# Recurrence stage of a hybrid decoder step: preparing a head pair on VectorE alone, decay factor in the exponentials, an own buffer, loads of factors moved

## The chip, the cores and the metric

The program runs on one core of a Trainium2 chip. Its time is the device time of one execution in microseconds (us). The engines are TensorE (PE in the profile, PEld for its weight loads), VectorE (DVE), ScalarE (ACT), GpSimd (POOL) and SyncE (SP). DMAs are issued here by SyncE and ScalarE, each in the order of its own instructions.

## The reference, cut to what matters

The reference is one step of a two-layer decoder on 512 prompt tokens and 8 samples of 8 new tokens. Each layer has a feed-forward block, three parallel branches (short convolution, RWKV-7 recurrence, differential attention) that gates merge, and another feed-forward block. The change touches the RWKV-7 branch, with 8 heads of width 64:

```python
w_log = -jax.nn.softplus(-(w0 + jnp.tanh(w_lo) @ w_up).astype(f32)) - 0.5
decay = jnp.exp(-jnp.exp(w_log))
a = jax.nn.sigmoid(a0 + a_lo @ a_up)
g = jax.nn.sigmoid(g_lo) @ g_up
kk = heads(k * k_k).astype(f32)
kk = kk * lax.rsqrt(jnp.maximum(jnp.sum(kk * kk, axis=-1, keepdims=True), 1e-24))
k = k * (1 + (a - 1) * k_a)
...
def step(S, inp):
    r_t, w_t, k_t, v_t, a_t, b_t = inp
    sa = jnp.einsum('bhvk,bhk->bhv', S, a_t)
    S = S * w_t[:, :, None, :] + sa[..., None] * b_t[:, :, None, :] + v_t[..., None] * k_t[:, :, None, :]
    return S, jnp.einsum('bhvk,bhk->bhv', S, r_t)
...
bonus = (jnp.sum(rh * kh * r_k, axis=-1, keepdims=True) * vh).reshape(B, T, D_B)
out = (yn.astype(z.dtype) + bonus) * g
```

Here `a_t` is -kk and `b_t` is kk times `a`. The log of the decay is exp(-0.5) times a sigmoid, with a minus sign; the kernel calls that factor `cmul`.

## The kernel before, in words

The kernel is written engine by engine, and each engine runs its own list in order. Semaphores count finished steps: `wait(engine, "name", p)` waits for the step of that name in turn `p`, `own` for all earlier steps of the same engine, and `did` counts a step. Every product of the dense stages is made of three matmuls, with operands split into a high and a low part.

The method `recurrence` is one stage. It runs once per layer, over `CB` = 4 head pairs (two heads of 64 on the 128 partitions). The 576 tokens (512 of the prompt, 64 of the samples) are `NW` = 9 windows of `W` = 64, taken in `NG` = 3 groups of `GW` = 3. One pair passes through these parts:

- Preparation. TensorE makes the sum of squares of `kk`, then the low-rank products for the decay, for `a` and for the gate `gg`, with the weights in `wa` and `gup`, and then fills its time with 16 steps (`filling`) of a gate projection that another stage needs. ScalarE makes the decay (`lw`), `a`, the root `sq`, and the exponentials `pin`, `pinv`, `pprev` of the running sum `cum` of the log decays. VectorE multiplies `lw` by `cmul`, scans it, and makes with GpSimd the operands `kp`, `AR` (two halves), `Kb`, `Bb`, and `tmp`, the `rkr` product from which TensorE makes the bonus.
- Gram products and turned tokens. For each window TensorE makes the Gram products of `Kb` and `Bb` with `AR` and turns three operands; VectorE masks the Gram matrix into `GM`, and ScalarE copies the turned tokens into `TM`.
- Inversion. From `GM` GpSimd makes, group by group, the first `TT` (a level mask, then the unit matrix added) and `Lm`. TensorE turns `TT`, ScalarE copies that into `T`, and five levels of products, copies and additions follow. Ahead of the first `T` copy ScalarE issues two loads of sample states into `Bb`.
- Scan over the eight prompt windows, one state after another, with a filling step here and there.
- Tail. ScalarE copies the final state into `so` and issues two stores of it; TensorE turns the sample states, ScalarE copies them to `Kb`, TensorE makes the from-states product, and ScalarE copies that into `so` again once the stores have landed. A last window, the norm of the outputs, and the new sample states follow. The next pair begins with TensorE waiting for `finals`.

At the start of the stage SyncE loads five tables and then the weights of the filling, while ScalarE stores the shift rows and then issues the three loads of the low-rank factors of the first pair. Those of the next pair ScalarE issues after `gg`, ahead of the exponentials. The lines that hold the copy of the turned states are these:

```python
                    Qt.wait(act, "from_states", p)
                    act.wait_ge(store, p * 64 + 96)
                    At.own(act)
                    At.did(act.activation(so[:], D[0][:, 0, 0:W], ACT.Copy), "from_states")
```

## Time and profile before

| | |
|---|---|
| median of 3 runs | 3939.77 us |
| the runs | 3939.8, 3939.77, 3931.22 us |
| the profiled execution | 3931.14 us |
| its span, first to last instruction | 3929.3 us |
| TensorE busy | 3617.9 us (92%) |
| VectorE, ScalarE, GpSimd busy | 1668.7, 1187.2, 368.0 us |
| mean granted TensorE clock | 0.954 of full speed |

The recurrence stage of layer 0 lies between 1044.8 and 1398.2 us of the span, that of layer 1 between 2970.0 and 3325.0. A granted clock of 1.00 is 2.4 GHz; the other level is 1.2 GHz, and a mean between them says that a stretch had some of both. Idle time in brackets is that of the engine just before the instruction, and the name behind the arrow is what ended it.

### The profile page before, as it was taken

The numbers are of one execution on the slowest core, as the hardware profiler recorded it, in microseconds if no ns is written. First come the engines' busy times: TensorE is split into PE (matmuls) and PEld (weight loads), VectorE is DVE, ScalarE is ACT, GpSimd is POOL, SyncE is SP. The second block draws the span as 40 slices with busy tenths as digits, with TensorE's granted clock in tenths as the row PEclk, the third lists the DMA queues.
The fourth block names the chain that finished last, engine by engine and source line by source line (L and its number), as shares of the span: only waits on it lengthen the run. The fifth ranks groups of instructions, "written<-read, shape, count | busy, mean of one in ns | idle before, by whom it ended". The sixth has DMA issues, their size and how long they took to land. (4 is left out here: it accounts for less than half of the span.)

```text
span 3929.3 us, 80618 instructions
## 1 busy us (share of the span) xinstructions
PE 3617.9 (92%) x32872; PEld 3406.8 (87%) x32872; DVE 1668.7 (42%) x2427; ACT 1187.2 (30%) x1857; POOL 368.0 (9%) x577
## 2 busy tenths in 40 slices
PE   6999899878899989999999998987888998999997
PEld 6999898756887779999999998986587777999997
DVE  4434523523544455434444344244244444644344
ACT  3222322333333333222332222233323333332222
POOL 0000003300133300000000000033002332000000
PEclk9999999978999989999999999998889999999998
DMA  2222233273211043222222322334621111522222
GB/s 84 74 87 82 73 100 107 91 262 101 62 43 34 27 157 90 84 80 83 77 86 76 90 75 70 104 113 145 230 75 39 43 34 59 156 81 79 86 76 71
DMA packets 524926, 352.76 MB, mean 90 GB/s; under 512 B 33314, under 2 KB 474572, under 8 KB 523954
## 3 DMA queue, kind: packets, MB, share of 16 engines
q1 hardware_dynamic: 503214, 342.64, 28.3%
q10 hardware_dynamic: 21508, 7.28, 0.8%
q8 instruction: 143, 2.34, 0.2%
q14 instruction: 61, 0.50, 0.0%
HBM read 321.34 MB, written 28.51 MB: 89 GB/s over the span
## 5 line engine op out<-in xcount | busy, mean ns | idle before, releaser
L660 PE MATMUL dense<-h_hi,whi 128*128 128x288 f32 x4032 | 1201.5, 298 | 35.5 <-DVE h_lo L378 17.0
L661 PE MATMUL dense<-h_lo,whi 128*128 128x288 f32 x4032 | 1193.9, 296 | 0.0
L662 PE MATMUL dense<-h_hi,wlo 128*128 128x288 f32 x4032 | 1189.7, 295 | 0.0
L644 DVE TENSOR_TENSOR wlo<-raw,whi 128x1024 fp32r<-128x1024 f32 (+1 forms) x444 | 518.0, 1167 | 1192.9 <-ACT whi L640 1192.8
L640 ACT ACTIVATE whi<-raw 128x1024 fp32r<-128x1024 f32 (+1 forms) x444 | 450.6, 1015 | 1200.2 <-PE dense L662 1137.5
L660 PEld LDWEIGHTS dense<-h_hi,whi 128*128 128x128 f32 x4032 | 759.7, 188 | 41.2 <-issue 22.7
L662 PEld LDWEIGHTS dense<-h_hi,wlo 128*128 128x128 f32 x4032 | 763.8, 189 | 0.0
L661 PEld LDWEIGHTS dense<-h_lo,whi 128*128 128x128 f32 x4032 | 761.5, 189 | 0.2
L660 PE MATMUL dense<-ffn_a_hi,whi 128*128 128x288 f32 x1408 | 416.8, 296 | 0.0
L661 PE MATMUL dense<-ffn_a_lo,whi 128*128 128x288 f32 x1408 | 415.4, 295 | 0.0
L662 PE MATMUL dense<-ffn_a_hi,wlo 128*128 128x288 f32 x1408 | 413.9, 294 | 0.0
L692 PE MATMUL dense<-h_hi,whi 128*128 128x288 f32 x768 | 262.1, 341 | 10.3 <-DVE wlo L678 10.3
L662 PEld LDWEIGHTS dense<-ffn_a_hi,wlo 128*128 128x128 f32 x1408 | 265.2, 188 | 0.0
L661 PEld LDWEIGHTS dense<-ffn_a_lo,whi 128*128 128x128 f32 x1408 | 264.3, 188 | 0.0
L660 PEld LDWEIGHTS dense<-ffn_a_hi,whi 128*128 128x128 f32 x1408 | 263.8, 187 | 0.0
L693 PE MATMUL dense<-h_lo,whi 128*128 128x288 f32 x768 | 230.3, 300 | 0.0
L694 PE MATMUL dense<-h_hi,wlo 128*128 128x288 f32 x768 | 229.7, 299 | 0.0
L630 POOL MEMSET junk<- 128x1 f32 x79 | 3.2, 98 | 2194.7 <-POOLq L623 2194.7
L692 PEld LDWEIGHTS dense<-h_hi,whi 128*128 128x128 f32 x768 | 147.8, 192 | 33.2 <-issue 18.4
L693 PEld LDWEIGHTS dense<-h_lo,whi 128*128 128x128 f32 x768 | 148.6, 193 | 4.0 <-issue 1.4
L694 PEld LDWEIGHTS dense<-h_hi,wlo 128*128 128x128 f32 x768 | 148.2, 193 | 0.0
L660 PE MATMUL dense<-y_hi,whi 128*128 128x288 f32 x384 | 118.5, 309 | 29.7 <-DVE y_lo L487 21.4
(331 smaller groups left out, 4868.7 us busy)
## 6 DMA issues: line engine op xcount, KB each, us to landing
raw<-in_w_in_dram SPq DMA_DIRECT2D x124, 512.0 KB, 3.9
raw<-in_ffn_w_gate_dram SPq DMA_DIRECT2D x88, 512.0 KB, 3.8
raw<-in_ffn_w_up_dram SPq DMA_DIRECT2D x88, 512.0 KB, 3.7
page<-in_cache_v_dram SPq DMA_DIRECT2D x128, 256.0 KB, 5.5
raw<-in_ffn_w_down_dram SPq DMA_DIRECT2D x64, 384.0 KB, 3.1
page<-in_cache_k_dram SPq DMA_DIRECT2D x96, 256.0 KB, 4.1
raw<-in_ffn_w_down_dram SPq DMA_DIRECT2D x64, 320.0 KB, 2.8
merge_gate<-gates_scratch SPq DMA_DIRECT2D x16, 864.0 KB, 5.2
```

The lines of the kernel that those rows point to most:

```text
L630: pool.memset(self.junk[:, i:i + 1], 0.0).then_inc(s, n)
L640: act.activation(self.whi[s][:, 0:n, :], self.raw[s][:, 0:n, :], ACT.Copy).then_inc(self.w_hi, 1)
L644: dve.tensor_tensor(self.wlo[s][:, 0:n, :], self.raw[s][:, 0:n, :], self.whi[s][:, 0:n, :].bitcast(F32), ALU.subtract)\
L660: pe.matmul(o, w_hi, hi[:, c, t], start=(first and c == 0), stop=False)
L661: pe.matmul(o, w_hi, lo[:, c, t], start=False, stop=False)
L662: mm = pe.matmul(o, w_lo, hi[:, c, t], start=False, stop=(last and c == chunks - 1))
L692: pe.matmul(o, w_hi, self.h_hi[:, c, t], start=(c == 0), stop=False)
L693: pe.matmul(o, w_hi, self.h_lo[:, c, t], start=False, stop=False)
L694: mm = pe.matmul(o, w_lo, self.h_hi[:, c, t], start=False, stop=(c == KD - 1))
```

## The change

Six things change, all within `recurrence`.

1. The multiplication of `lw` by `cmul` goes. The scan runs over the unscaled sigmoid, and the three exponentials get `cmul` or `-cmul` as their scale.
2. VectorE makes `kp` (two instructions), `a` times `kk`, and the `r` half of `AR`, which GpSimd made. Between the masks it also makes the first `TT` of each group; GpSimd keeps the first `Lm`.
3. ScalarE makes the three exponentials ahead of `gg`.
4. The loads of the first pair's low-rank factors are issued by SyncE at the start of the stage, as soon as GpSimd has cleared `wa`, ahead of the tables. Those of the next pair are issued by ScalarE after the last `TM` copy.
5. The turned states get a tile `carried` of their own, and the wait for the store in front of that copy goes.
6. TensorE waits for `vb` instead of `r` ahead of the Gram products, and for `TT` from VectorE instead of GpSimd; VectorE waits for its own earlier steps at the first inversion level, too.

The diff, cut to its core:

```diff
-        SP, Xs, Us, so = (tile(n, [P, W]) for n in ("SP", "Xs", "Us", "so"))
+        SP, Xs, Us, so, carried = (tile(n, [P, W]) for n in ("SP", "Xs", "Us", "so", "carried"))
...
+        def low_rank(eng, p):
+            eng.dma_start(wa[0:64, 0, :], win_("w_up_w", p)).then_inc(wload, 16)
+            eng.dma_start(wa[64:128, 1, :], win_("a_up_w", p)).then_inc(wload, 16)
+            eng.dma_start(gup[:], win_("g_up_w", p)).then_inc(wload, 16)
...
             def _(sp):
+                G.wait(sp, "wa")
+                low_rank(sp, 0)
...
-                    both(u_out, lambda r: so[r, :], lambda r: eye[r, :], True, False)
+                    both(u_out, lambda r: carried[r, :], lambda r: eye[r, :], True, False)
...
+                    Vt.wait(act, "cum", p)
+                    At.own(act)
+                    At.did(act.activation(pin[:], cum[:], ACT.Exp, scale=cmul), "pin")
+                    At.own(act)
+                    At.did(act.activation(pinv[:], cum[:], ACT.Exp, scale=-cmul), "pinv")
+                    Vt.wait(act, "before", p)
+                    At.own(act)
+                    At.did(act.activation(pprev[:], lw[:], ACT.Exp, scale=cmul), "pprev")
                     Qt.wait(act, "g", p)
                     At.own(act)
                     At.did(act.activation(two(gg[:]), E[0][:, :, 0:NH], ACT.Copy), "gg")
-                    if p + 1 < CB:
-                        low_rank(p + 1)
...
+                    if p + 1 < CB:
+                        low_rank(act, p + 1)
                     Vt.wait(act, f"gm{NW - 1}", p)
...
                     Qt.wait(act, "from_states", p)
-                    act.wait_ge(store, p * 64 + 96)
                     At.own(act)
-                    At.did(act.activation(so[:], D[0][:, 0, 0:W], ACT.Copy), "from_states")
+                    At.did(act.activation(carried[:], D[0][:, 0, 0:W], ACT.Copy), "from_states")
...
-                    Vt.did(dve.tensor_scalar(lw[:], lw[:], cmul, None, ALU.mult))
-                    Vt.own(dve)
                     Vt.did(dve.tensor_tensor_scan(cum[:], carry[:], lw[:], 0.0, ALU.mult, ALU.add), "cum")
+                    At.wait(dve, "a", p)
+                    Vt.did(dve.tensor_scalar(kp[:], a[:], v0("k_a"), omka[:, ds(p, 1)], ALU.mult, ALU.add))
                     Vt.own(dve)
                     Vt.did(dve.tensor_tensor(lw[:], cum[:], lw[:], ALU.subtract), "before")
+                    Vt.did(dve.tensor_tensor(kp[:], kp[:], zr(1), ALU.mult), "kp")
...
+                    At.wait(dve, "pin", p)
+                    Vt.did(dve.tensor_tensor(AR[:, :, W:], zr(0).rearrange("p (w s) -> p w s", w=NW), win(pin[:]), ALU.mult), "r")
...
-                    Gt.wait(dve, "kka", p)
+                    Vt.did(dve.tensor_tensor(a[:], kk[:], a[:], ALU.mult))
...
+                        if w % GW == GW - 1:
+                            g = w // GW
+                            Vt.own(dve)
+                            Vt.did(dve.tensor_tensor(TT[:, grp(g), :], GM[:, grp(g), 0, 0:W],
+                                                     lev[:, 0:1, :].to_broadcast([P, GW, W]), ALU.mult))
+                            Vt.own(dve)
+                            Vt.did(dve.tensor_tensor(TT[:, grp(g), :], TT[:, grp(g), :],
+                                                     eye[:].unsqueeze(1).to_broadcast([P, GW, W]), ALU.add), f"tt0_{g}")
```

On ScalarE this stands in a row between the root `sq` and the first `T` copy of the first pair, before the change:

```order
385 L1859 ACTIVATE rwkv_sq<-rwkv_pprev 128x576
386 L1862 ACTIVATE rwkv_gg<-extra 128x576
387 L1830 DMA rwkv_wa<-in_w_up_w_dram 64x128
388 L1831 DMA rwkv_wa<-in_a_up_w_dram 64x128
389 L1832 DMA rwkv_gup<-in_g_up_w_dram 128x128
390 L1866 ACTIVATE rwkv_pin<-rwkv_cum 128x576
391 L1868 ACTIVATE rwkv_pinv<-rwkv_cum 128x576
392 L1871 ACTIVATE rwkv_pprev<-rwkv_lw 128x576
393 L1875 ACTIVATE rwkv_TM<-dense 128x192 x9
394 L1879 DMA rwkv_Bb<-in_state_wkv_dram 64x8x64 x2
395 L1885 ACTIVATE rwkv_over_T<-extra 128x192 x2
```

And in the changed kernel, at the same place of ScalarE:

```order
382 L1859 ACTIVATE rwkv_sq<-rwkv_pprev 128x576
383 L1862 ACTIVATE rwkv_pin<-rwkv_cum 128x576
384 L1864 ACTIVATE rwkv_pinv<-rwkv_cum 128x576
385 L1867 ACTIVATE rwkv_pprev<-rwkv_lw 128x576
386 L1870 ACTIVATE rwkv_gg<-extra 128x576
387 L1874 ACTIVATE rwkv_TM<-dense 128x192 x9
388 L1639 DMA rwkv_wa<-in_w_up_w_dram 64x128
389 L1640 DMA rwkv_wa<-in_a_up_w_dram 64x128
390 L1641 DMA rwkv_gup<-in_g_up_w_dram 128x128
391 L1880 DMA rwkv_Bb<-in_state_wkv_dram 64x8x64 x2
392 L1886 ACTIVATE rwkv_over_T<-extra 128x192 x2
```

The three DMA issues of the next pair's factors moved from ahead of the exponentials to between the nine `TM` copies and the two state loads. On VectorE, from the mask of the first window to the first inversion level (where `over_W` is the tile `W1`), the changed kernel has this in a row, where before there stood the nine masks alone:

```order
462 L1996 TENSOR_TENSOR rwkv_over_GM<-extra,rwkv_gmask 128x256 x3
463 L2000 TENSOR_TENSOR rwkv_over_TT<-rwkv_over_GM,rwkv_lev 128x192
464 L2003 TENSOR_TENSOR rwkv_over_TT<-rwkv_over_TT,rwkv_eye 128x192
465 L1996 TENSOR_TENSOR rwkv_over_GM<-extra,rwkv_gmask 128x256 x3
466 L2000 TENSOR_TENSOR rwkv_over_TT<-rwkv_over_GM,rwkv_lev 128x192
467 L2003 TENSOR_TENSOR rwkv_over_TT<-rwkv_over_TT,rwkv_eye 128x192
468 L1996 TENSOR_TENSOR rwkv_over_GM<-extra,rwkv_gmask 128x256 x3
```

Two instructions of each group came over from GpSimd and stand between the masks of one group and those of the next.

## Rows read from the trace of the kernel before

**Rows 1.** Timeline, preparation of (0, 1): start us, us, engine, line; idle before in brackets.

```profile
1139.68 0.74 ACT L1850 ACTIVATE rwkv_lw<-dense,vec_all 128x576 f32<-128x576 f32 x1
1140.45 0.46 DVE L1965 TENSOR_SCALAR rwkv_lw<-rwkv_lw 128x576 f32<-128x576 f32 x1 [1.36 <-ACT rwkv_lw L1850]
1140.95 1.36 DVE L1967 TENSOR_TENSOR_SCAN rwkv_cum<-rwkv_carry,rwkv_lw 128x576 f32<-128x576 f32 x1
...
1145.53 1.44 POOL L2082 TENSOR_TENSOR rwkv_a<-rwkv_kk,rwkv_a 128x576 f32<-128x576 f32 x1 [0.70 <-DVE rwkv_kk L1972]
1145.56 2.03 DVE L1975 SCALAR_TENSOR_TENSOR rwkv_tmp<-rwkv_kp,vec_all,z 128x576 f32<-128x576 f32 x1
...
1150.35 0.76 DVE L1984 TENSOR_TENSOR rwkv_Bb<-rwkv_a,rwkv_pinv 128x576 f32<-128x576 f32 x1
```

**Rows 2.** Timeline of TensorE ahead of the Gram products, (0, 0) and (0, 1).

```profile
1067.90 0.44 PE L1691 MATMUL extra<-rwkv_AR,rwkv_Kb 64*64 64x128 f32 x4 [0.66 <-issue]
...
1150.36 0.44 PE L1691 MATMUL extra<-rwkv_AR,rwkv_Kb 64*64 64x128 f32 x4 [1.48 <-issue]
1151.16 0.43 PE L1691 MATMUL extra<-rwkv_AR,rwkv_Bb 64*64 64x128 f32 x4 [0.37 <-DVE rwkv_Bb L1984]
1152.02 0.48 PE L1699 MATMUL dense<-rwkv_eye,rwkv_Bb 64*64 64x64 f32 x4 [0.43 <-DVE rwkv_bonus L1987]
```

**Rows 3.** Windows, Gram stretches: start:end, us, busy per engine, PEclk, DMA; five summed.

```profile
1068.60:1076.80 8.20, 7.67 (x196) 7.43 (x198) 4.63 (x11) 2.97 (x9) 3.71 (x7) 1.00 0.01 4
...
1151.10:1160.70 9.60, 9.11 (x196) 8.87 (x198) 4.58 (x11) 2.98 (x9) 3.60 (x7) 0.82 0.01 2
...
sum 49.50, PE 47.40 PEld 46.04 DVE 22.91 ACT 14.81 POOL 18.52; mean PE 9.48 PEld 9.21 DVE 4.58 ACT 2.96 POOL 3.70
```

**Rows 4.** Timeline, (0, 1): factor loads, last `TM` copy, first `T` copy, TensorE's turn.

```profile
1144.08 0.53 ACTq L1830 DMA_DIRECT2D rwkv_wa<-in_w_up_w_dram  x1
...
1145.29 0.60 ACTq L1832 DMA_DIRECT2D rwkv_gup<-in_g_up_w_dram  x1
...
1160.37 0.33 ACT L1875 ACTIVATE rwkv_TM<-dense 128x192 f32<-128x192 f32 x1 [0.46 <-PE dense L1699]
...
1161.94 0.56 PE L1705 MATMUL dense<-rwkv_eye,rwkv_over_TT 64*64 64x64 f32 x12 [0.93 <-POOL rwkv_over_TT L2095]
1162.22 0.75 ACT L1885 ACTIVATE rwkv_over_T<-extra 128x192 f32<-128x192 f32 x2 [1.52 <-issue]
```

**Rows 5.** Copy of the turned states: timeline in (0, 1); its line: waiters, us, times.

```profile
1208.41 0.22 ACT L1915 ACTIVATE rwkv_so<-dense 128x64 f32<-128x64 f32 x1 [2.70 <-DMA out_wkv_prompt_dram<-rwkv_so]
...
  PE dense L1729: 7.4, 5
```

**Rows 6.** Windows, tails of (0, 0), (0, 3), (1, 3); five others summed.

```profile
1119.50:1135.70 16.20, 15.62 (x208) 12.39 (x209) 5.22 (x8) 4.99 (x11) 5.63 (x4) 1.00 0.18 55
...
1377.30:1396.80 19.50, 18.64 (x208) 14.91 (x208) 4.04 (x7) 4.02 (x9) 0.00 (x0) 0.82 0.06 19
...
3308.10:3323.60 15.50, 15.50 (x208) 12.30 (x208) 4.03 (x7) 3.98 (x9) 0.00 (x0) 1.00 0.07 22
...
sum 99.80, PE 92.19 PEld 73.12 DVE 25.97 ACT 24.99 POOL 28.16; mean PE 18.44 PEld 14.62 DVE 5.19 ACT 5.00 POOL 5.63
```

**Rows 7.** Timeline of (0, 0): second weight copy, decay, last operand.

```profile
1053.52 1.06 ACT L674 ACTIVATE whi<-raw 128x1024 fp32r<-128x1024 f32 x1 [0.61 <-DMA raw<-in_w_in_dram]
...
1056.32 0.74 ACT L1850 ACTIVATE rwkv_lw<-dense,vec_all 128x576 f32<-128x576 f32 x1 [0.45 <-PE dense L1666]
...
1067.89 0.76 DVE L1984 TENSOR_TENSOR rwkv_Bb<-rwkv_a,rwkv_pinv 128x576 f32<-128x576 f32 x1
```

**Rows 8.** Timeline of (0, 0): GpSimd beside a mask of VectorE.

```profile
1072.06 0.59 POOL L2093 TENSOR_TENSOR rwkv_over_TT<-rwkv_over_GM,rwkv_lev 128x192 f32<-128x192 f32 x1 [5.67 <-DVE rwkv_over_GM L1992]
...
1072.19 0.42 DVE L1992 TENSOR_TENSOR rwkv_over_GM<-extra,rwkv_gmask 128x256 f32<-128x256 f32 x1 [0.36 <-PE extra L1691]
```

**Rows 9.** Windows, inversion of (0, 1), columns as in rows 3.

```profile
1163.00:1180.00 17.00, 16.55 (x498) 15.88 (x494) 11.28 (x30) 5.78 (x15) 7.53 (x13) 1.00 0.21 60
```

More of the change, by code:

```diff
@@ L1678, in _ @@
                     spread(D[0], self.halves[:], tmp, "bonus")
-                    Gt.wait(pe, "r", p)
+                    Gt.wait(pe, "vb", p)
                     Vt.wait(pe, "ar", p)
@@ L1711, in _ @@
                     for g in range(NG):
-                        Gt.wait(pe, f"tt0_{g}", p)
+                        Vt.wait(pe, f"tt0_{g}", p)
                         turn(0, g)
@@ L1862, in _ @@
                     At.did(act.activation(two(gg[:]), E[0][:, :, 0:NH], ACT.Copy), "gg")
-                    if p + 1 < CB:
-                        low_rank(p + 1)
-                    Vt.wait(act, "cum", p)
-                    act.activation(pin[:], cum[:], ACT.Exp)
-                    At.own(act)
-                    At.did(act.activation(pinv[:], cum[:], ACT.Exp, scale=-1.0), "pinv")
-                    Vt.wait(act, "before", p)
-                    At.own(act)
-                    At.did(act.activation(pprev[:], lw[:], ACT.Exp), "pprev")
                     for w in range(NW):
@@ L1951, in _ @@
                     self.fill_lo(dve, k)
+                V.own(dve)
                 def next_lo(k):
@@ L1999, in _ @@
                             Qt.wait(dve, f"dt{j}_{g}", p)
-                            if j > 1:
-                                Vt.own(dve)
+                            Vt.own(dve)
                             Vt.did(dve.tensor_tensor(TT[:, grp(g), :], TT[:, grp(g), :], blocks(inv_bank(g)), ALU.add), f"tt{j}_{g}")
@@ L2069, in _ @@
                         pool.wait_ge(tables, 80)
-                        V.wait(pool, "omka")
                     Gt.own(pool)
@@ L2074, in _ @@
                     Gt.did(pool.memset(S[0][:], 0.0), "s0")
-                    At.wait(pool, "a", p)
-                    Gt.own(pool)
-                    Gt.did(pool.tensor_scalar(kp[:], a[:], v0("k_a"), omka[:, ds(p, 1)], ALU.mult, ALU.add))
-                    Gt.own(pool)
-                    Gt.did(pool.tensor_tensor(kp[:], kp[:], zr(1), ALU.mult), "kp")
-                    Vt.wait(pool, "kkn", p)
-                    Gt.own(pool)
-                    Gt.did(pool.tensor_tensor(a[:], kk[:], a[:], ALU.mult), "kka")
-                    At.wait(pool, "pinv", p)
-                    Gt.own(pool)
-                    Gt.did(pool.tensor_tensor(AR[:, :, W:], zr(0).rearrange("p (w s) -> p w s", w=NW), win(pin[:]), ALU.mult), "r")
-                    Vt.wait(pool, "operands", p)
-                    Qt.wait(pool, "bonus", p)
                     for g in range(NG):
@@ L2090, in _ @@
                         LT = GM[:, grp(g), 0, 0:W]
-                        m = lambda j: lev[:, j:j + 1, :].to_broadcast([P, GW, W])
+                        m = lev[:, 1:2, :].to_broadcast([P, GW, W])
                         Gt.own(pool)
-                        Gt.did(pool.tensor_tensor(TT[:, grp(g), :], LT, m(0), ALU.mult))
-                        Gt.own(pool)
-                        Gt.did(pool.tensor_tensor(TT[:, grp(g), :], TT[:, grp(g), :],
-                                                  eye[:].unsqueeze(1).to_broadcast([P, GW, W]), ALU.add), f"tt0_{g}")
-                        Gt.own(pool)
-                        Gt.did(pool.tensor_tensor(Lm[:, grp(g), :], LT, m(1), ALU.mult), f"lm1_{g}")
+                        Gt.did(pool.tensor_tensor(Lm[:, grp(g), :], LT, m, ALU.mult), f"lm1_{g}")
                     for j in range(2, 6):
```

15 lines of the change are left out of this document (4 added, 11 removed).

## Prediction

> **What bounds the kernel now.** I read the page first: TensorE is busy 92% of the span, so only an edit that shortens what TensorE waits for, or that changes the clock it is granted, can move the end. The change touches the recurrence stage alone, which runs once in each of two layers, four head pairs each; with two windows over those stages, then the timeline of each engine inside one pair, I followed one pair from its first product to its last. Pairs are named (layer, pair), counted from 0; the rows are those of (0, 1), and six of the eight pairs, the second to fourth of each layer, repeat it within 0.1 us. Three waits matter there.
>
> First, the preparation. ScalarE makes the decay, VectorE and GpSimd share what follows, and TensorE, after its filling products, stands before the Gram products [rows 2]. From the start of the decay at 1139.68 to the end of the last operand (`Bb`) at 1151.11 are 11.43 us [rows 1].
>
> Second, the turned triangles. The inversion begins when ScalarE copies `T`, and ScalarE first issues two state loads; the copy starts 1.85 us after the start of the last `TM` copy [rows 4].
>
> Third, the tail. The copy of `so` waits until an earlier store out of the same buffer has landed; TensorE lost 7.4 us to that in five pairs [rows 5].
>
> The clock rides on these. In the Gram stretch three pairs took about 8.2 us each at full clock, five took 49.5 us together, with a mean granted clock of 0.82 in the row shown [rows 3]: 2.4 GHz with a piece at 1.2. In the tail two pairs took 16.2 and 15.5 at full clock, and the five with the store wait 99.8 in sum; (0, 3), with no store wait, took 19.5 at 0.82 [rows 6].
>
> **The change, part by part.**
>
> *Preparation, six later pairs.* The multiplication of the log decay goes (0.46), and VectorE takes over four GpSimd instructions. The new chain is: decay 0.74; scan 1.36; one two-factor instruction for `kp`, priced as the 0.46 of the removed one; then nine instructions on whole tiles at the 0.76 that `Bb` takes when GpSimd is quiet, among them the `rkr` product, which took 2.03 while a GpSimd product of 1.44 ran beside it [rows 1]. That is 0.74 + 1.36 + 0.46 + 9 x 0.76 = 9.40, and eleven seams of some 0.05 (bounds 0.03 and 0.1: the rows leave 0.04 between the multiplication and the scan) make 10.0. The exponentials no longer stand behind three DMA issues on ScalarE, so they should be ready as VectorE comes to them. 11.43 - 10.0 = 1.43, in six pairs -8.6 us (bounds -5 and -9.5). TensorE gets all of it, because it idles 0.37 before the `Bb` product and 0.43 before the first token product [rows 2], and both follow `Bb`. Its own work ahead of the Gram products is no floor: it ended at 1150.36 - 1.48 = 1148.88, although the last of it waits for `rkr`, and the new `Bb` is there at 1139.68 + 10.0 = 1149.7.
>
> *First pair of each layer.* The low-rank factors now go out on SyncE ahead of five tables and the first weight loads, instead of on ScalarE behind the shift rows. TensorE waits for the last of them today; but ScalarE's second weight copy, at 1053.52, waited for its load too, and a table load and the decay at 1056.32 stand right behind it [rows 7]. That load now goes out behind three more issues and a wait for the cleared `wa`, so I expect the decay 0.3 to 1.9 us later and the chain 2.3 shorter; what is late next is the filling on TensorE, which may start with a low clock. I put 0 (bounds -4 and +6 for both).
>
> *The low-rank loads of the next pair.* They leave a place where they delayed the exponentials, and go behind the last `TM` copy, in front of the state loads and `T`. Three issues took from 1144.08 to 1145.89, 1.81 us, and nothing makes them wait for the end of the copy ahead of them. Today the state issues wait for the end of that copy, which takes 0.33 [rows 4], so 1.81 - 0.33 = 1.48 us are new, less a seam 1.45. Nothing covers them: `T` is already late by the state issues, and TensorE waits for it. Six pairs have a next one: +8.7 us (bounds +8 and +11). GpSimd's late `TT` (0.93 of idle on TensorE [rows 4]) comes about 0.4 earlier from VectorE, but `T` ends the wait anyway.
>
> *Own buffer for the turned states.* The store wait goes: -7.4 us (bounds -6.4 and -7.4), since in the pairs without it the copy follows the product at once.
>
> *Clock in the tail.* Five tails at the 15.9 of the two undisturbed would be 79.5, so they lose 99.8 - 79.5 = 20.3, of which 7.4 is the wait itself and 12.9 is the clock that falls behind it. (0, 3) lost clock without that wait, so I give back four fifths: -10.3 (bounds 0 and -12.9).
>
> *Clock in the Gram stretch.* 49.5 - 5 x 8.2 = 8.5 us are lost. Today TensorE idles 1.48 + 0.37 + 0.43 = 2.28 there; in (0, 0) 0.66 and the same two small ones, 1.46, cost no clock [rows 2]. New: about 0.15 before the first product, since `AR` is ready earlier, 1.1 before `Bb`'s (the product with `a` now stands between them) and 0.43: 1.7, between the two. Half: -4.3 (bounds 0 and -8.5).
>
> *Clock in the inversion.* Idle there grows from about 1.0 to 2.4, as much as cost five pairs their clock before the Gram products. That loss was 9.6 - 8.2 = 1.4 each [rows 3]; with three chances in four in six pairs +6.3 (bounds 0 and +9).
>
> *VectorE in the Gram stretch.* A group of three windows gives it 3 x (0.42 + 0.36) = 2.34 [rows 8]. It now needs three masks and two products on 128x192, at most 0.42 each like the mask on 128x256: 5 x 0.42 and seams of 0.05 are 2.35. It just fits; for one more wait per inversion step and a little lateness I put +1.8 for eight pairs (bounds 0 and +4.5). GpSimd keeps one instruction of 0.59 per group, which starts on the same signal. A mask ran at 0.42 beside it [rows 8], but a mask reads PSUM. The Trainium skill (SBUF — State Buffer, "Who interferes with whom") says that VectorE and GpSimd share a port pair under an exclusive lock; `rkr` at 2.03 beside GpSimd agrees [rows 1]. By that rule the two new products, which read SBUF alone, could wait out the 0.59 in each group, the last Gram product would be 0.3 late, and the sum would end near 3919 instead of 3917.
>
> **Sum.** -8.6 + 0 + 8.7 - 7.4 - 10.3 - 4.3 + 6.3 + 1.8 = -13.8. The profiled execution took 3931.1 (span 3929.3 and 1.8 around it): 3917.3. The runs shown stand at two levels, two at 3939.8 and one at 3931.2, with the profile at the lower. I do not know at which the new runs lie, and take the forecast nearly half way between them: 3921.
>
> **Rivals** (against the profile's own time).
>
> *The clock does not follow these waits*, but the many small products of tail and Gram stretch. For it: (0, 3) fell without the store wait. Against: (0, 0) and (1, 3) run the same small products at full clock. Without the three clock terms: -8.6 + 8.7 - 7.4 + 1.8 = -5.5, 3926.
>
> *The clock stays high everywhere*: the inversion's products follow closely enough, and both other losses come back. -8.6 + 8.7 - 7.4 - 12.9 - 8.5 + 1.8 = -26.9, 3904.
>
> *Slower: the late `T` leaves the whole inversion at the lower clock.* The stretch is TensorE's own, 16.55 busy of 17.0 [rows 9]. One piece of low clock in the Gram stretch, 0.18 x 2 x 9.6 = 3.5 us, lost 1.4, four tenths; 17 us of it lose 7. Six pairs: 42 instead of 6.3, +21.9, 3953. It turns the sum once the inversion loses over 3.3 us per pair (6.3 + 13.8, by six). Against it: every fall in the Gram stretches shown ended within the stretch or soon after.
>
> *The store wait was not what held the tail*, the from-states product ends as late: no gain there, no clock. +8.7 - 8.6 - 4.3 + 6.3 + 1.8 = +3.9, 3935. Against it: TensorE waited for this copy in five pairs, and ScalarE for the store, 2.70 in the row [rows 5].
>
> **How the numbers follow.** Forecast 0.47 (3909 to 3928), clock indifferent 0.21, clock high 0.17, slower 0.08, store wait idle 0.07. The range 3901 to 3936 leaves out the slower case and the far end of the high one. About 0.3%, 11.8 us, is what a measurement of this kernel can tell from no change. The forecast lies only just beyond that, so I count three quarters of it as faster: 0.35, with 0.17 of the high clock and a little of the indifferent one, 0.54; slower 0.08; the rest, 0.38, the same.
>
> **What would show it.** Decay to `Bb` near 10 us and GpSimd idle there; the `T` copy 3.3 us after the last `TM` copy in six pairs, 1.85 in (0, 3) and (1, 3); no store wait before the turned states; tails near 16 at granted clock 1.00; Gram stretches nearer 8.2; inversions with a granted clock under 1.00. The prediction is wrong if ScalarE's three issues hide, if tails stay near 20, if the masks come late from VectorE, or if the first pairs start over 3 us later.

## The result and the profile after

The changed kernel took 3915.45 us (median of 5 runs, 3907.90 to 3921.62), the kernel before 3936.80 (5 runs, 3931.22 to 3939.80): ratio 0.9947, 95% interval 0.9930 to 0.9964. The forecast was 3921, the range 3901 to 3936. The profiled execution took 3919.14 (span 3917.4), 12.0 less than before's 3931.14.

That difference is not the work of the change alone. Between the clearing of `wa` and 2.0 us after the start of the last copy of the sample states, the two recurrence stages took 353.68 and 355.32 us before and 346.58 and 344.90 after: -17.5 in sum. The code outside them is the same in all 14 kernels profiled for this study, and took 3217.2 to 3231.9 in them; before had 3220.3 there and after 3225.9, which is 5.6 more. So I read the stages, pair by pair, and leave the rest.

The preparation of (0, 1), timelines of ScalarE, VectorE and TensorE (start us, us, engine, line; idle before in brackets), answers to [rows 1, 2]:

```profile
1145.82 0.74 ACT L1850 ACTIVATE rwkv_lw<-dense,vec_all 128x576 f32<-128x576 f32 x1
...
1150.94 0.82 DVE L1977 SCALAR_TENSOR_TENSOR rwkv_tmp<-rwkv_kp,vec_all,z 128x576 f32<-128x576 f32 x1
...
1154.66 0.76 DVE L1988 TENSOR_TENSOR rwkv_Bb<-rwkv_a,rwkv_pinv 128x576 f32<-128x576 f32 x1
...
1155.48 0.44 PE L1699 MATMUL extra<-rwkv_AR,rwkv_Bb 64*64 64x128 f32 x4 [0.73 <-DVE rwkv_Bb L1988]
1156.34 0.33 PE L1707 MATMUL dense<-rwkv_eye,rwkv_Bb 64*64 64x64 f32 x4 [0.43 <-DVE rwkv_bonus L1991]
```

The decay starts at 1145.82 and `Bb` ends at 1155.42: 9.60 us, where 11.43 stood and 10.0 was forecast. `rkr` (the product into `rwkv_tmp`) takes 0.82 with GpSimd quiet, not 2.03. TensorE idles 0.73 + 0.43 = 1.16 instead of 2.28.

The Gram stretch of the same pair, by engine (GpSimd, VectorE, TensorE):

```profile
1158.69 0.76 POOL L2090 TENSOR_TENSOR rwkv_over_Lm<-rwkv_over_GM,rwkv_lev 128x192 f32<-128x192 f32 x1 [17.36 <-DVE rwkv_over_GM L1996]
...
1159.03 0.63 DVE L2003 TENSOR_TENSOR rwkv_over_TT<-rwkv_over_TT,rwkv_eye 128x192 f32<-128x192 f32 x1
1159.76 0.95 DVE L1996 TENSOR_TENSOR rwkv_over_GM<-extra,rwkv_gmask 128x256 f32<-128x256 f32 x2
...
1160.24 0.44 PE L1699 MATMUL extra<-rwkv_AR,rwkv_Kb 64*64 64x128 f32 x4 [0.19 <-DVE rwkv_over_GM L1996]
```

VectorE's addition takes 0.63 and GpSimd's mask 0.76 while they run beside each other; the masks of the next group then come two at a time, and TensorE waits 0.19 for them. `T` and what stands in front of it, ScalarE and TensorE, answering to [rows 4]:

```profile
1164.06 0.33 ACT L1874 ACTIVATE rwkv_TM<-dense 128x192 f32<-128x192 f32 x1 [0.86 <-PE dense L1707]
1164.06 0.53 ACTq L1639 DMA_DIRECT2D rwkv_wa<-in_w_up_w_dram  x1
...
1165.98 1.33 ACTq L1880 DMA_DIRECT2D rwkv_Bb<-in_state_wkv_dram  x2
1167.41 0.76 ACT L1886 ACTIVATE rwkv_over_T<-extra 128x192 f32<-128x192 f32 x2 [3.02 <-issue]
...
1167.80 1.55 PE L1713 MATMUL extra<-rwkv_over_T,rwkv_over_Lm 64*64 64x64 f32 x24 [1.99 <-ACT rwkv_over_T L1886]
```

The issues begin with the last `TM` copy, and `T` comes 3.35 us after its start, as forecast; TensorE stands still for 1.99. This is the late `T` of the text below. Windows of Gram stretch, inversion and tail of (0, 1), and the inversion of (0, 3), which has no low-rank loads in front (start:end, us, busy per engine, PEclk, DMA), answering to [rows 3, 6, 9]:

```profile
1156.34:1164.06 7.72, 7.34 (x180) 7.06 (x182) 5.72 (x13) 2.65 (x9) 1.52 (x2) 1.00 0.01 3
1167.41:1187.41 20.00, 18.60 (x516) 17.96 (x516) 11.73 (x31) 6.45 (x17) 7.55 (x13) 0.92 0.20 57
1209.83:1225.02 15.19, 15.16 (x202) 11.94 (x198) 5.19 (x8) 4.56 (x11) 5.64 (x4) 1.00 0.20 58
...
1333.34:1352.82 19.48, 17.83 (x516) 16.99 (x516) 11.73 (x31) 6.45 (x18) 7.56 (x13) 1.00 0.12 32
```

Gram stretch and tail are at the full clock; the inversion behind a late `T` is not. The same cuts through all pairs give the table below, for this kernel and for those of the experiments. Each number is the sum of eight stretches, in us; in brackets stands how many of the eight have a mean granted clock under 0.95; of such a stretch the text says that it fell. The cuts lie at the start of the decay, of the first transposition, of the ninth `TM` copy, of the first `T` copy, of the first `Xs` copy, of the copy of the final state and of the copy of the sample states; scan (178.3 to 179.5) and the last stretch (28.0 to 28.4) have no column, but the last column holds them.

| kernel | preparation | Gram | `TM` to `T` | inversion | tail | eight pairs |
|---|---|---|---|---|---|---|
| before | 100.5 | 63.9 (5) | 15.8 | 150.9 (0) | 147.6 (6) | 686.1 |
| after | 86.9 | 61.7 (0) | 25.4 | 160.2 (6) | 123.2 (0) | 665.0 |
| buffer_alone | 100.5 | 65.1 (5) | 15.4 | 150.6 (0) | 126.6 (1) | 666.0 |
| prep_alone | 86.7 | 55.2 (0) | 15.3 | 153.2 (0) | 153.3 (6) | 671.4 |
| loads_alone | 99.8 | 67.4 (6) | 25.4 | 156.0 (4) | 160.0 (7) | 716.1 |
| loads_behind | 86.1 | 61.7 (0) | 15.3 | 153.9 (0) | 130.5 (2) | 655.2 |
| busy_gap | 88.0 | 61.7 (0) | 26.2 | 164.1 (0) | 122.4 (0) | 670.0 |
| mask_gpsimd | 87.8 | 55.2 (0) | 25.0 | 156.9 (3) | 125.3 (1) | 658.1 |
| wait_split | 87.5 | 57.4 (0) | 25.2 | 156.9 (3) | 130.7 (2) | 665.4 |
| all_behind | 86.5 | 61.7 (0) | 3.4 | 161.5 (0) | 122.9 (0) | 642.5 |
| first_loads | 86.3 | 61.7 (0) | 25.0 | 161.3 (5) | 126.7 (1) | 668.5 |
| best | 86.3 | 55.2 (0) | 3.4 | 160.9 (0) | 129.0 (2) | 641.2 |
| best_tail | 86.3 | 55.3 (0) | 3.4 | 160.4 (0) | 127.1 (0) | 638.8 |
| final | 86.6 | 55.2 (0) | 3.4 | 158.9 (0) | 127.2 (1) | 638.2 |

The table begins at the decay; what the change does ahead of it shows in the first pair of each layer alone. Timelines of (0, 0): GpSimd and SyncE before, then GpSimd, SyncE, ScalarE and VectorE after, answering to [rows 7]:

```profile
1045.14 0.31 POOL L2056 MEMSET rwkv_wa<- 128x256 f32 x1
...
1047.10 7.59 SPq L668 DMA_DIRECT2D raw<-in_w_in_dram  x3
```

```profile
1046.95 0.31 POOL L2067 MEMSET rwkv_wa<- 128x256 f32 x1
...
1047.29 0.54 SPq L1639 DMA_DIRECT2D rwkv_wa<-in_w_up_w_dram  x1
...
1051.50 7.53 SPq L668 DMA_DIRECT2D raw<-in_w_in_dram  x3
...
1057.81 1.06 ACT L674 ACTIVATE whi<-raw 128x1024 fp32r<-128x1024 f32 x1 [0.50 <-DMA raw<-in_w_in_dram]
...
1071.30 0.76 DVE L1991 TENSOR_TENSOR rwkv_bonus<-dense,z 128x576 f32<-128x576 f32 x1 [1.52 <-PE dense L1674]
```

The weight loads go out 4.55 us after the start of the clearing of `wa`, where it was 1.96 before; the weight copy, the filling and the bonus behind it come late, and what the shorter chain gives is lost in front of the bonus.

### The profile page after: what moved, and what is told of

It is laid out like the page before. It is cut to its first block and busy times, and to the rows that moved or that the text cites. A ratio compares the mean times of both kernels' runs of the same rounds, so it can differ in the third digit from the quotient of the medians.

```text
span 3917.4 us, 80600 instructions
## 1 busy us (share of the span) xinstructions
PE 3604.2 (92%) x32872; PEld 3397.1 (87%) x32872; DVE 1685.3 (43%) x2499; ACT 1188.9 (30%) x1857; POOL 294.6 (8%) x497
## 5 line engine op out<-in xcount | busy, mean ns | idle before, releaser
L660 PE MATMUL dense<-h_hi,whi 128*128 128x288 f32 x4032 | 1201.6, 298 | 35.5 <-DVE h_lo L378 17.1
L693 PEld LDWEIGHTS dense<-h_lo,whi 128*128 128x128 f32 x768 | 147.6, 192 | 3.7 <-issue 1.4
```

Of the source, the lines that this page charges most:

```text
L660: pe.matmul(o, w_hi, hi[:, c, t], start=(first and c == 0), stop=False)
L693: pe.matmul(o, w_hi, self.h_lo[:, c, t], start=False, stop=False)
```

## Experiments

The theory was: TensorE is short of work only at a few waits, each costs its own length, and a wait between many small products also costs clock; the late `T` gives back most of what the preparation and the buffer bring. The main rival: the clock falls for reasons of its own. Each time stands beside runs of the kernel before on the same chip; what ran once has no interval.

### The low-rank loads behind `T` (loads_behind)

```diff
-                    if p + 1 < CB:
-                        low_rank(act, p + 1)
...
                         elif j == 1:
                             next_hi(p * per)
+                    if p + 1 < CB:
+                        low_rank(act, p + 1)
```

> The changed kernel with one thing moved: the three low-rank loads of the next pair are issued behind the second level's T copies and the weight rounding there, not between the last TM copy and the first T copy. Theory (late T is what slows TensorE): in the six pairs that have a next pair, last TM copy to first T copy falls from 3.4 us (4.1 in the third pair of a layer) to the 1.85 us of the fourth pairs, 9 us in all, and the granted clock of the inversion goes from 0.93 back to 1.00, so that first T copy to first Xs copy falls from 20.0 to 20.5 us to about the 19.3 us of the fourth pairs, 6 us more; the two recurrence stages get 15 us shorter than in the changed kernel. Rival (the clock there falls for another reason, as the first mask's work on VectorE): the 9 us come back, first T to first Xs stays at 20.2 us, clock 0.93: 9 us.

Measured: ratio 0.9915 (0.9901 to 0.9929), 3905.00 against 3939.07. ScalarE's timeline and the inversion's window, (0, 1):

```profile
1166.70 1.33 ACTq L1878 DMA_DIRECT2D rwkv_Bb<-in_state_wkv_dram  x2
1168.13 0.75 ACT L1884 ACTIVATE rwkv_over_T<-extra 128x192 f32<-128x192 f32 x2 [1.52 <-PE dense L1713]
...
1168.13:1187.24 19.11, 17.71 (x516) 16.98 (x516) 11.71 (x31) 6.45 (x18) 7.52 (x13) 1.00 0.24 67
```

`T` gains 10.1 us in the eight pairs and the inversion 6.3, with the clock at 1.00 in all: 16.4, where the theory had 15. Two tails of layer 0 fell to 0.75 and 0.82 here, which took 7.3 back in this execution; see the last three experiments.

### Own buffer alone (buffer_alone)

```diff
-                    act.wait_ge(store, p * 64 + 96)
                     At.own(act)
-                    At.did(act.activation(so[:], D[0][:, 0, 0:W], ACT.Copy), "from_states")
+                    At.did(act.activation(carried[:], D[0][:, 0, 0:W], ACT.Copy), "from_states")
```

> The kernel before with one thing of the change: its own buffer for the turned states, without the wait for the stores. Theory (the store wait costs its own length and takes TensorE's clock with it): the tails from the copy of the final state to the copy of the finals fall from 15.2 to 20.7 us to 15.1 to 15.9 us in all eight pairs, granted clock 1.00 in all, sum of the eight from 147.6 to about 125: some 22 us, of which 7.4 are the wait itself. Rival (only the wait itself comes back, the low clock in the tail has another cause): the sum falls by 7.4 us to about 140 and windows at 0.7 to 0.8 stay in the tails. Nothing else of the pair moves by more than 0.3 us in either.

Measured: ratio 0.9941 (0.9924 to 0.9957), 3913.46 against 3939.07. Windows, the tails of (0, 1) and (0, 3):

```profile
1208.92:1224.11 15.19, 15.15 (x202) 11.94 (x197) 5.18 (x8) 4.55 (x11) 5.63 (x4) 1.00 0.20 57
...
1374.07:1393.31 19.24, 18.26 (x202) 14.52 (x197) 4.05 (x7) 3.61 (x10) 0.00 (x0) 0.82 0.06 19
```

The tails fall by 21.0 us, 7.4 of wait and 13.6 of clock, and nothing else moves but a Gram stretch or two. Seven tails are at full clock, not eight: (0, 3), which never had the store wait, stays at 0.82. In total time this one edit brings as much as the whole change (0.9941 and 0.9947); the other five together add nothing to it that these runs can tell.

### The late `T` with TensorE kept busy (busy_gap)

```diff
                         turn(0, g)
+                    for _ in range(6):
+                        pe.matmul(E[0][:, 0, 0:NH], self.halves[:], gg[:, 0:NH], start=True, stop=True)
```

> The changed kernel with six products more in each pair, 128x128 by 288 columns, behind the turn of the first masked blocks; their result is read by nobody, and in the six pairs with late T they fill the 2 us in which TensorE waits for T. T comes as late as in the changed kernel. Theory (the clock falls because TensorE stands still there): the granted clock of the inversion is 1.00 in all eight pairs, and first T copy to first Xs copy is 19.2 to 19.5 us in place of 20.0 to 20.5. In the two fourth pairs the products hold the path up by 1 to 2 us. Rival (the clock falls whatever TensorE does in that gap): the inversion stays at 0.93 and first T to first Xs stays at 20.2 us or grows.

Measured: one time, 3930.92. TensorE's timeline and the window of (0, 1):

```profile
1169.22 3.18 PE L1723 MATMUL extra<-rwkv_gg,halves 128*128 128x288 f32 x12
1172.32 0.92 PE L1713 MATMUL extra<-rwkv_over_T,rwkv_over_Lm 64*64 64x64 f32 x24
...
1171.44:1191.05 19.61, 18.60 (x520) 17.33 (x519) 11.72 (x31) 6.45 (x17) 7.55 (x13) 1.00 0.19 54
```

`T` is as late as in the changed kernel, but TensorE works through the gap, and the clock is 1.00 in all eight inversions. That is the theory's sign, in one execution. My price of the products was wrong: they take 3.2 us, not the 2 that they were to fill, and hold the next products up, so the inversions are longer in sum.

### The first mask on GpSimd (mask_gpsimd) and behind VectorE (wait_split)

mask_gpsimd gives both operations on `TT` back to GpSimd; wait_split only changes what GpSimd's own mask waits for:

```diff
-                        Vt.wait(pool, f"gm{g * GW + GW - 1}", p)
+                        Vt.wait(pool, f"tt0_{g}", p)
```

> The changed kernel with the first mask and the addition of the unit matrix (two operations per group of three windows) back on GpSimd. Theory (VectorE paces the Gram products): the first transposition to the ninth TM copy takes 6.9 us in place of 7.72 in all eight pairs, 6.6 us in all, the spacing of the TM copies is 0.79 us throughout; the turned blocks are ready later by GpSimd's longer operations, which delays T only in the fourth pairs. Rival (the back-to-back masks wait for GpSimd's hold on the shared port, which is longer now): the 7.72 us stay or grow.

> The changed kernel with one wait changed: GpSimd starts its mask of a group behind VectorE's addition of the unit matrix, so that the two no longer run beside each other. Theory (part of the slower Gram pace is the interference of two engines that both work on SBUF alone, the rest is VectorE's added work): VectorE's addition falls from 0.63 to about 0.36 us and GpSimd's mask from 0.76 to 0.59; the first transposition to the ninth TM copy falls from 7.72 to about 7.2 us in all pairs. Rival (the work alone does it): the two durations or the 7.72 us stay. The first pairs and the inversion move by less than 0.3 us in either.

Measured: one time each, 3914.48 and 3915.02. Windows of mask_gpsimd, Gram stretch and inversion of (0, 1), inversion of (0, 2):

```profile
1159.84:1166.75 6.91, 6.91 (x180) 6.91 (x182) 3.74 (x9) 2.64 (x9) 3.53 (x6) 1.00 0.01 4
1170.11:1189.21 19.10, 17.71 (x516) 17.01 (x516) 11.71 (x31) 6.44 (x17) 7.52 (x13) 1.00 0.21 60
...
1252.47:1273.38 20.91, 19.51 (x516) 18.88 (x516) 11.72 (x31) 6.44 (x17) 7.53 (x13) 0.87 0.20 55
```

Timelines of wait_split, VectorE and GpSimd, and the window of its Gram stretch, (0, 1):

```profile
1157.25 0.36 DVE L2003 TENSOR_TENSOR rwkv_over_TT<-rwkv_over_TT,rwkv_eye 128x192 f32<-128x192 f32 x1
...
1157.69 0.59 POOL L2090 TENSOR_TENSOR rwkv_over_Lm<-rwkv_over_GM,rwkv_lev 128x192 f32<-128x192 f32 x1 [18.15 <-DVE rwkv_over_TT L2003]
...
1154.57:1161.74 7.17, 7.17 (x180) 7.06 (x182) 5.17 (x13) 2.65 (x9) 1.19 (x2) 1.00 0.02 3
```

Both theories hold to 0.05 us: of the 0.82 that a Gram stretch lost, 0.55 was the two engines beside each other (0.63 and 0.76 against 0.36 and 0.59 apart) and 0.27 VectorE's added work. Three of the six inversions behind a late `T` keep the clock, in either kernel: the wait alone does not decide it. Whether the denser Gram stretch in front spares them is not shown; in first_loads, where that stretch is as long as in the changed kernel, one of six kept it too. So wait_split's inversions moved by over 3 us in sum, where I expected less than 0.3. The first pair of layer 1 took 27.56 us from the start of the stage to the first transposition there, 27.34 in mask_gpsimd and 27.07 in busy_gap, against 25.16 in the changed kernel: in wait_split ScalarE waits 7.12 us for the first weights, not 5.43. Why they land later is open.

### The loads alone on the kernel before (loads_alone)

The diff is the move of `low_rank(p + 1)` behind the `TM` loop, nothing else.

> The kernel before with one thing of the change: the low-rank loads of the next pair are issued behind the TM copies, in front of T. Theory (late T costs its own length and part of TensorE's clock): last TM copy to first T copy grows by 1.45 us in the six pairs that have a next pair, 8.7 us; in three to six of them the inversion falls to a clock of 0.92 and takes 1.0 to 1.4 us longer, 3 to 8 us; the exponentials, which no longer wait for the issues, come up to 1.2 us earlier, and the chain from the sigmoid to the last operand is at most that much shorter. Sum of the eight pairs 690 to 700 us. Rival (at this kernel's Gram pace the clock stays): inversion 18.8 us at 1.00 in all, sum about 688 to 695 us.

Measured: one time, 3963.24; eight pairs 716.1, 16 above what I expected. `T` costs 9.6, the inversions 5.1 with four of six at 0.92, as in the theory. The rest is in the Gram stretches (+3.5) and the tails (+12.3), where ScalarE's waits for the store are within 0.2 us of before's (2.77 to 2.81 in four of five pairs) but the clock is lower for longer. Of the 12.3, 3.1 are the tail of (0, 0), which fell behind a wait of 0.72 for `Kb`. Why a late `T` should cost the rest, 25 us further on, these runs do not say; the kernel ran once.

### The preparation alone (prep_alone)

It is loads_behind with the mask on GpSimd, the shared buffer and its wait back, and `low_rank(act, 0)` back behind the shift rows.

> The preparation of the change without the rest of it: VectorE prepares a pair alone and the decay factor lies in the exponentials, as in the changed kernel; the turned states share the buffer with the final states again and wait for the stores, the first mask is on GpSimd again, the first pair's low-rank loads are again the last on ScalarE's queue before the loop, and the low-rank loads of the next pair stand out of the way, behind the second level's T copies. Theory (the shorter wait of TensorE ahead of the Gram products is what keeps their clock up; the store wait is what takes it in the tail): preparation chain 9.6 us, Gram stretch 6.9 us at clock 1.00 in all eight pairs, T as before, inversion near 19 us at 1.00; tails as in the kernel before, 18 to 20.7 us at 0.82 to 0.91 in six or seven of eight. Sum of the eight pairs 665 us (686.1 in the kernel before). Rival (the Gram clock of the changed kernel came from the buffer or the first mask's place): Gram stretches of 8.4 us and more at 0.8 in four to five pairs, sum about 673 us.

Measured: ratio 0.9963 (0.9949 to 0.9977), 3920.75 against 3937.72. Timeline of ScalarE and windows of the Gram stretch and the tail, (0, 1):

```profile
1209.68 0.22 ACT L1916 ACTIVATE rwkv_so<-dense 128x64 f32<-128x64 f32 x1 [2.81 <-DMA out_wkv_prompt_dram<-rwkv_so]
...
1154.39:1161.29 6.90, 6.90 (x180) 6.90 (x182) 3.74 (x9) 2.64 (x8) 3.53 (x6) 1.00 0.01 4
1204.68:1224.42 19.74, 18.38 (x202) 14.13 (x197) 5.19 (x8) 4.55 (x10) 5.63 (x4) 0.83 0.16 44
```

The Gram clock is back in all eight without the buffer and without the moved mask: it came with the shorter chain, after which TensorE idles 0.72 + 0.43 there. The moved low-rank loads do not bring it, since loads_alone moves them too and six of its Gram stretches fell. The sum is near the rival's, but by the tails, 5.7 slower than before; where they were to tell the theories apart, in the Gram stretch, the theory holds.

### All five issues behind `T` (all_behind)

The state loads are moved to the same place as the low-rank loads.

> The changed kernel with all five issues moved behind the second level's T copies and the weight rounding: the three low-rank loads and the two loads of the sample states. Theory (whatever ScalarE issues between the last TM copy and the first T copy is paid by the inversion): the last TM copy to the first T copy falls from the 1.85 us with the two state loads in front to about 0.9 us, and the pairs get 0.5 to 1.0 us shorter than with the low-rank loads alone moved, 4 to 8 us in the eight; sum of the eight pairs about 640 us (665.0 in the changed kernel) where no tail falls to the low clock. Rival (the third turned block, which waits for VectorE's last addition, is next in line): the first T copy comes earlier, but first Xs does not; the sum stays at 646 to 648 us without a low tail. The state loads arrive 40 us before their use in both.

Measured: ratio 0.9908 (0.9887 to 0.9930), 3899.19 against 3938.27. Timelines of ScalarE and TensorE, (0, 1):

```profile
1163.70 0.33 ACT L1874 ACTIVATE rwkv_TM<-dense 128x192 f32<-128x192 f32 x1 [0.86 <-PE dense L1707]
1164.13 0.75 ACT L1879 ACTIVATE rwkv_over_T<-extra 128x192 f32<-128x192 f32 x2
...
1164.89 0.56 PE L1713 MATMUL dense<-rwkv_eye,rwkv_over_TT 64*64 64x64 f32 x12 [0.54 <-DVE rwkv_over_TT L2003]
```

The first `T` copy now starts 0.42 us after the last `TM` copy; `TM` to first `Xs` falls from 169.2 in loads_behind to 164.9: 4.3 us, the lower end of the theory. The rival's next wait is there as well: the turn of the third block stands 0.54 us for VectorE's addition.

### The first pair's loads (first_loads)

On SyncE's queue, `G.wait(sp, "wa")` and `low_rank(sp, 0)` go behind the first two weight loads.

> The changed kernel with one thing moved: on SP's queue the three low-rank loads of the first pair are issued behind the tables and the first two weight loads of the filling products, not ahead of them. Theory (the three issues and the wait for the zeroed tile push the weight loads, their rounding on ScalarE and with it the first sigmoid back by 2 us): start of the stage to the first sigmoid falls from 13.2 to 11.2 us in both layers, the start of the filling products comes 2 us earlier too, and the wait of the first transposition for the bonus shrinks from 2.3 to about 1 us; start to first transposition falls from 25.2 us to 22 to 23 us, 5 us in the two layers. Rival (the sigmoid then waits for the later low-rank weights): start to first transposition stays within 0.5 us of 25.2 us.

Measured: one time, 3920.74. SyncE and ScalarE in (0, 0):

```profile
1050.76 1.10 SPq L668 DMA_DIRECT2D raw<-in_w_in_dram  x2
1051.90 1.91 SPq L1639 DMA_DIRECT2D rwkv_wa<-in_w_up_w_dram  x1
...
1060.97 0.74 ACT L1850 ACTIVATE rwkv_lw<-dense,vec_all 128x576 f32<-128x576 f32 x1 [1.05 <-PE dense L1674]
```

Start of the stage to first transposition: 23.80 and 23.30, in the changed kernel 25.16 twice; 3.2 us for both layers together, of the 5 expected. The decay then waits for the product with the low-rank factors, as the rival has it, but only for 1 us.

### Together (best, best_tail, final)

best: all five issues behind `T`, the first mask of two groups on GpSimd and of the third on VectorE, and the order of first_loads. best_tail moves two filling products in every tail; final moves one, in the first and fourth pairs, and drops a wait:

```diff
-                    filling(3)
+                    filling(4 if p in (0, CB - 1) else 3)
                     At.wait(pe, "s0s", p)
...
                             Qt.wait(dve, f"dt{j}_{g}", p)
-                            Vt.own(dve)
+                            if j > 1:
+                                Vt.own(dve)
```

> Four things together: all five issues behind the second level's T copies; the first mask and the unit matrix of the first two groups on GpSimd and of the third on VectorE; the first pair's low-rank loads behind the first weight loads on SP's queue; the rest as in the changed kernel. Theory (the terms add up): the first transposition to the ninth TM copy takes 6.9 us, T follows within 1 us, clock 1.00 in Gram stretch and inversion of all pairs, sum of the eight pairs about 632 us (665.0 in the changed kernel, 686.1 before) and 2 us less at each start: some 35 us less than the changed kernel, about 3880 us, ratio to the kernel before 0.984 to 0.988. Rival (the removed waits come back as others, or the clock falls in other stretches, as in the tails of two pairs where only the low-rank loads were moved): sum of the pairs over 642 us, ratio 0.989 or more.

> The fastest version so far with two filling products moved: five in place of three ahead of the state products in the tail, one in place of three behind the turn of the last states. They fill the 0.7 to 1.1 us in which TensorE waits for the copy of the turned sample states. Theory (that wait is what lets the clock fall in the tails of the first and fourth pair of layer 0): all eight tails at clock 1.00 and 15.1 to 16.3 us, 7.5 us less in the sum of the pairs than there (641.2), and up to 0.7 us per pair at the end, where the two products are gone: 628 to 635 us. Rival (the fall there has another cause): one or two tails of layer 0 still take 18 us and more at 0.75 to 0.82.

> The fastest version (four things together) with two more edits. First, one filling product is moved, in the first and fourth pair of a layer alone, from behind the turn of the last states to the place ahead of the state products in the tail; it shortens the wait of 0.67 to 0.80 us that TensorE has there in these two pairs of layer 0 and in no other pair. Second, VectorE's first addition to the turned blocks in the second level no longer waits for VectorE's own copies, as in the kernel before; that wait stands for the 0.32 us by which the levels of the changed kernel are longer than before at the same clock. Theory: all eight tails at clock 1.00, 15.2 us, at most 15.6 us in the first and fourth pairs, 7.5 us less than in the fastest version (641.2 us for the eight pairs); first T copy to first Xs copy 0.3 us less in each pair, 2.6 us; sum 630 to 633 us. Rival for the first: a wait of half the length still takes the clock, 18 us and more in one or two tails of layer 0. Rival for the second: the copies are done by then anyway and the stretch stays within 0.1 us.

Measured: best 3893.45 against 3938.27, ratio 0.9881 (0.9863 to 0.9899); best_tail 3893.97 against 3937.72, 0.9893 (0.9878 to 0.9909); final 3889.19 against 3933.84, 0.9884 (0.9863 to 0.9905). All three beat both kernels: their intervals lie below the changed kernel's. Nothing tells the three apart, and none reached the sum of the pairs that its theory had (641.2 for 632, 638.8 for 628 to 635, 638.2 for 630 to 633). Timelines of best in the tail of (0, 0), ScalarE and TensorE, then two rows of TensorE of final, (0, 0) and (0, 3):

```profile
1122.58 2.01 ACTq L1908 DMA_DIRECT2D out_wkv_prompt_dram<-rwkv_so  x2
1124.69 0.60 ACT L1912 ACTIVATE rwkv_Kb<-extra 128x512 f32<-128x512 f32 x1 [2.14 <-issue]
...
1125.34 1.10 PE L1776 MATMUL dense<-rwkv_AR,rwkv_Kb 64*64 64x8 f32 x32 [0.80 <-ACT rwkv_Kb L1912]
```

```profile
1120.37 1.10 PE L1776 MATMUL dense<-rwkv_AR,rwkv_Kb 64*64 64x8 f32 x32 [0.80 <-ACT rwkv_Kb L1912]
...
1361.32 1.10 PE L1776 MATMUL dense<-rwkv_AR,rwkv_Kb 64*64 64x8 f32 x32 [0.20 <-ACT rwkv_Kb L1912]
```

In best only the tails of (0, 0) and (0, 3) fell, and only there does TensorE wait for `Kb`: the two store issues ahead of it took 2.01 and 1.89 us, in the other pairs 1.18 to 1.26. best_tail closes that gap and has all eight tails at 1.00, at a price: 15.89 each instead of 15.19, because two products are more than the other six pairs had room for. In final the wait of (0, 3) shrank to 0.20 and its clock stayed; in (0, 0) the issues took 2.40 this time, the wait stayed at 0.80 and the tail fell to 0.82. The dropped wait of VectorE (it stands at `j` = 1, the first level of VectorE's loop) brought 1.9 of the 2.6 expected in the inversions: from the third `T` copy of the first level to that of the third are 7.02 us in every pair, 7.34 to 7.37 in best.

## Why the prediction came out as it did

The range held the time, and every term had the right sign except that of the first pairs, which was put at nothing. Term by term, in the two stages, from the table and the runs:

| term | forecast | measured |
|---|---|---|
| preparation, six later pairs | -8.6 | -10.9 |
| first pairs | 0 | +1.0 |
| low-rank loads in front of `T` | +8.7 | +9.7 |
| store wait and clock in the tail | -17.7 | -24.4 |
| clock in the Gram stretch | -4.3 | -8.7 |
| VectorE in the Gram stretch, one more wait | +1.8 | +9.5 |
| clock in the inversion | +6.3 | +6.3 |
| sum | -13.8 | -17.5 |

*Preparation.* The mechanism was right; eleven seams of 0.05 were too dear, since five of them overlap by 0.08 or 0.09 and all eleven come to some 0.1 in sum. From decay to first transposition 12.34 became 10.52, six times, so TensorE did get all of the 1.83 by which the chain is shorter.

*First pairs.* "I put 0" hid two opposite terms: the chain and the wait for the bonus give 2.6 back (26.47 to 23.82 for both layers), the decay comes 3.6 later. first_loads shows the order on SyncE's queue to be behind 2.6 of the 3.6.

*Low-rank loads.* Right: 1.81 of issue less what hid. loads_behind takes it away alone and gets it all back.

*Tail.* The mechanism was right, the size was not. The five tails with the store wait came back whole, from 97.6 to 75.9 us: 7.4 of wait and 14.3 of clock, of which I had given back four fifths of 12.9 because (0, 3) had lost clock without a store wait. (0, 3) was no argument against the mechanism, as these lines of before show, ScalarE and TensorE: its two store issues take 2.07 us, and TensorE waits 0.86 for `Kb`, another wait in the same place.

```profile
1377.97 2.07 ACTq L1907 DMA_DIRECT2D out_wkv_prompt_dram<-rwkv_so  x2
...
1380.80 1.10 PE L1768 MATMUL dense<-rwkv_AR,rwkv_Kb 64*64 64x8 f32 x32 [0.86 <-ACT rwkv_Kb L1911]
```

That (0, 3) kept its clock in the changed kernel (19.10 to 16.29) is luck, not the buffer: its wait for `Kb` is still there, 1.12 us, and buffer_alone left it at 19.24. In loads_behind the waits of (0, 0) and (0, 3) took the 7.3 us back, and the tails fell by 17.1 there, near the forecast's 17.7.

*Clock in the Gram stretch.* I chose half; all five came back. The new idle is 1.16, not 1.7, under the 1.46 that cost (0, 0) no clock. prep_alone shows that the shorter chain does it. Here too the wait does not decide alone: (0, 3) of before idled the same 2.28 as the five and kept its clock.

*VectorE.* The step that failed. "It just fits" counted at most 0.42 for each of the two products beside GpSimd, and the term, +1.8 with a bound of +4.5, came out at +9.5. wait_split measures 0.55 us per pair, 4.4 in all, for the two engines beside each other: apart, the two instructions take 0.36 and 0.59. The Trainium skill (SBUF — State Buffer, "Who interferes with whom") was weighed at +2 us there, and these runs agree with its rule that the two engines share one port pair under a lock. The ends show it: in the preparation of (0, 1) before, the four VectorE instructions on whole tiles that began beside one of GpSimd ended 0.60 to 0.62 us after it, whenever they had begun, and in the Gram stretch of the changed kernel the addition ends 0.21 us after GpSimd's mask (1159.66 and 1159.45). VectorE's own load adds 0.27 per pair (2.2). The wait for its own copies in the first level, about 0.3 per pair, makes most of the 3.0 in the inversion (loads_behind, 153.9 at full clock, against 150.9 before).

*Clock in the inversion.* It measures 6.3 (160.2 against loads_behind's 153.9), the forecast's size, but that is luck: six of six fell, by 1.05 each, not three in four by 1.4. busy_gap, where none of the six fell, shows as far as one execution can that TensorE's standing still is needed for it; mask_gpsimd and wait_split, with three of six, show that it is not enough.

That the sum came within 4 us is luck as well: two errors cancel, VectorE (+7.7) against tail and Gram clock (-11.1), and preparation, tail, VectorE and, by 0.2, the Gram clock lie outside the bounds that I gave them. In the profiled execution the code outside the stages took 5.6 us more than before, which brings its 3919.14 close to the 3917.3 of the sum. The rival that the clock is indifferent to these waits is refuted by buffer_alone and busy_gap. The slower case, a whole inversion at the lower clock, is refuted by the windows at 0.92, and the idle store wait by buffer_alone. The high clock everywhere was right for tail and Gram stretch alone.

## What to carry to other kernels

A DMA issue on ScalarE's queue took some 0.6 us of ScalarE here, and it is free only where nobody waits for the instruction behind it: a change that shortened the preparation by 1.8 us per pair lost 1.6 of it again, and 1.05 of clock, by placing three issues ahead of a copy that TensorE needed. Where a low granted clock stands in the row behind a wait, count the wait one and a half to three times (here 16.0 for 9.7 of late `T`, 21.0 for 7.4 of store wait), and price the clock by comparing the same stretch at both levels in the same trace. Try each part of a bundled change alone: here one edit of six had the whole gain, and the others became a gain once the loads and the first mask stood elsewhere (best, 0.9881).

## What the runs showed of the hardware that was not expected

In 112 tails (14 kernels, eight each) the clock followed the waits of TensorE. All 16 with a wait of 1.15 to 2.54 us for the copy behind the store had a mean granted clock under 0.95. So had 13 of the 21 whose longest wait was one of 0.52 to 1.17 us for `Kb`, and none of the other 75. What decides among the 21 is open, and it differs between executions: 0.75 and 1.12 us cost no clock in after, 0.52 and 1.11 did in loads_behind.

Two store issues on ScalarE's queue took 1.73 to 2.40 us in the first and fourth pair of layer 0 in before, after, loads_behind, all_behind, best and final, and 1.18 to 1.26 in the other pairs. In busy_gap it was 2.27 in (1, 1), and 1.26 and 1.18 in those two. Long issues are not a matter of stores alone: in the changed kernel one of the three factor loads took 1.43 us in (0, 2) and 1.37 in (1, 2), not 0.6, so `T` comes 4.1 to 4.2 us behind the last `TM` copy there. Why an issue takes longer is open.

Without any late `T` no inversion had a clock under 0.95 in eight kernels (64 inversions); behind a late `T` with TensorE idle, 21 of 30 had.
